# A blocked triangular inverse in three groups of heads instead of two, with the matrix engine's order skewed by one group

### Which function is being tuned?

```python
def step(state, inp):
    r_t, w_t, k_t, v_t, kk_t, a_t = inp
    sa = jnp.einsum('bhvk,bhk->bhv', state, kk_t)
    state = (state * w_t[:, :, None, :]
             - sa[..., None] * (kk_t * a_t)[:, :, None, :]
             + v_t[..., None] * k_t[:, :, None, :])
    return state, jnp.einsum('bhvk,bhk->bhv', state, r_t)
_, y = lax.scan(step, state0, (time_major(r), time_major(decay), ...))
```

### Which lines change?

The eight heads of a turn go in groups of three, three and two. The third PSUM tile is MM, which before held V's products for the chain (LG times V) while the inverse ran; those now stand behind the last level's T, with a wait for the mask of each group. TensorE's order in a level is T of group 0, X of group 2 of the level before, T of group 1, X of group 0, T of group 2, X of group 1. VectorE masks and ScalarE copies three times in a level instead of two. In the fourth turn, `gate_products(1)`, one product of 128x512, stands before T of group 0 and before T of group 2, as it stood before and after the pair of T. What VectorE and ScalarE do between the levels stays where it was in their order.

```diff
-        INV = (ACC[1], TPP)
+        INV = (ACC[1], MM, TPP)
...
+        THIRDS = (range(0, 3), range(3, 6), range(6, 8))
+
+        def inverse(n, turned, rows):
+
+            return INV[n // 3][rows, turned, CHUNK * (n % 3):CHUNK * (n % 3) + CHUNK]
...
                 if (g, t) == (1, 1):
                     mod_sums(l, 2)
 
-                for h in range(2):
-                    if h:
+                for third, group in enumerate(THIRDS):
+                    if third == 1:
                         mod_units(l, unit + in_grams, unit + in_grams + behind_turn)
-                    pe.wait_ge(sem["xt_ready"], c.next("xt_ready"))
-                    if i and h == 0:
+                    if third < 2:
+                        pe.wait_ge(sem["xt_ready"], c.next("xt_ready"))
+                    if i and third == 0:
                         pe.wait_ge(sem["y_done"], c.next("y_done", 2))
-                    for n in range(4):
+                    if third == 1:
+                        pe.wait_ge(sem["lg_ready"], c.next("lg_ready"))
+                    for n in group:
                         for ch, tok in enumerate(CHUNKS):
-                            xt, one = XX[tok, 4 * h + n, 1, :], K_[tok, C_ID64:C_ID64 + CHUNK]
-                            mm(INV[h][tok, 0, CHUNK * n:CHUNK * n + CHUNK], xt, one, start=True, stop=True)
-                            last = mm(INV[h][CHUNKS[1 - ch], 1, CHUNK * n:CHUNK * n + CHUNK], one, xt,
+                            xt, one = XX[tok, n, 1, :], K_[tok, C_ID64:C_ID64 + CHUNK]
+                            mm(inverse(n, 0, tok), xt, one, start=True, stop=True)
+                            last = mm(inverse(n, 1, CHUNKS[1 - ch]), one, xt, start=True, stop=True)
+                    last.then_inc(sem["u_ready"], 1)
+
+                def level_t(third):
+                    pe.wait_ge(sem["x_ready"], c.next("x_ready"))
+                    for n in THIRDS[third]:
+                        for ch, tok in enumerate(CHUNKS):
+                            last = mm(inverse(n, 0, CHUNKS[1 - ch]), LG[tok, n, 0:CHUNK], XX[tok, n, 0, :],
                                       start=True, stop=True)
+                    last.then_inc(sem["t_ready"], 1)
+
+                def level_x(third):
+                    pe.wait_ge(sem["tm_ready"], c.next("tm_ready"))
+                    for n in THIRDS[third]:
+                        for ch, tok in enumerate(CHUNKS):
+                            across = CHUNKS[1 - ch]
+                            xt, tm = XX[across, n, 1, :], TM[across, n, :]
+                            mm(inverse(n, 0, tok), xt, tm, start=True, stop=True)
+                            last = mm(inverse(n, 1, across), tm, xt, start=True, stop=True)
                     last.then_inc(sem["u_ready"], 1)
 
-                pe.wait_ge(sem["lg_ready"], c.next("lg_ready"))
+                for j in range(1, 6):
+                    fill = i == 3 and j > 1
+                    if fill:
+                        gate_products(1)
+                    level_t(0)
+                    if j > 1:
+                        level_x(2)
+                    level_t(1)
+                    if j < 5:
+                        level_x(0)
+                    if fill:
+                        gate_products(1)
+                    level_t(2)
+                    if j < 5:
+                        level_x(1)
                 if (g, t) == (1, 0) or l and (g, t) == (0, 1):
                     pe.wait_ge(sem["v_ready"], c.next("v_ready"))
+                pe.wait_ge(sem["tm_ready"], c.next("tm_ready"))
+                for n in range(8):
+                    for ch, tok in enumerate(CHUNKS):
+                        mm(Y_[n % 2][side(ch, n), place(n)], LG[tok, n, P + CHUNK:P + 2 * CHUNK],
+                           V[tok, t, head(g, n)], start=n < 2, stop=False)
+                pe.wait_ge(sem["tm_ready"], c.next("tm_ready"))
                 for n in range(8):
                     for ch, tok in enumerate(CHUNKS):
                         mm(M[n % 2][side(ch, n), place(n)], LG[tok, n, P:P + CHUNK], V[tok, t, head(g, n)],
                            start=n < 2, stop=False)
-
-                for j in range(1, 6):
-                    for h in range(2):
-                        if i == 3 and j > 1 and h == 0:
-                            gate_products(1)
-                        pe.wait_ge(sem["x_ready"], c.next("x_ready"))
-                        for n in range(4):
-                            for ch, tok in enumerate(CHUNKS):
-                                last = mm(INV[h][CHUNKS[1 - ch], 0, CHUNK * n:CHUNK * n + CHUNK],
-                                          LG[tok, 4 * h + n, 0:CHUNK], XX[tok, 4 * h + n, 0, :], start=True, stop=True)
-                        last.then_inc(sem["t_ready"], 1)
-                    if i == 3 and j > 1:
-                        gate_products(1)
-                    if j == 5:
-                        pe.wait_ge(sem["tm_ready"], c.next("tm_ready"))
-                        for n in range(8):
-                            for ch, tok in enumerate(CHUNKS):
-                                mm(Y_[n % 2][side(ch, n), place(n)], LG[tok, n, P + CHUNK:P + 2 * CHUNK],
-                                   V[tok, t, head(g, n)], start=n < 2, stop=False)
-                        pe.wait_ge(sem["tm_ready"], c.next("tm_ready"))
-                        for n in range(8):
-                            for ch in range(2):
-                                across = CHUNKS[1 - ch]
-                                last = mm(TP[n % 2][side(ch, n), place(n)], TM[across, n, :], XX[across, n, 1, :],
-                                          start=True, stop=True)
-                            if n >= 6:
-                                last.then_inc(sem["u_ready"], 1)
-                        break
-                    for h in range(2):
-                        pe.wait_ge(sem["tm_ready"], c.next("tm_ready"))
-                        for n in range(4):
-                            for ch, tok in enumerate(CHUNKS):
-                                across = CHUNKS[1 - ch]
-                                xt, tm = XX[across, 4 * h + n, 1, :], TM[across, 4 * h + n, :]
-                                mm(INV[h][tok, 0, CHUNK * n:CHUNK * n + CHUNK], xt, tm, start=True, stop=True)
-                                last = mm(INV[h][across, 1, CHUNK * n:CHUNK * n + CHUNK], tm, xt,
-                                          start=True, stop=True)
+                pe.wait_ge(sem["tm_ready"], c.next("tm_ready"))
+                for n in range(8):
+                    for ch in range(2):
+                        across = CHUNKS[1 - ch]
+                        last = mm(TP[n % 2][side(ch, n), place(n)], TM[across, n, :], XX[across, n, 1, :],
+                                  start=True, stop=True)
+                    if n >= 6:
                         last.then_inc(sem["u_ready"], 1)
                 pe.wait_ge(sem["x_ready"], c.next("x_ready", 2))
...
-                for h in range(2):
-                    act.wait_ge(sem["u_ready"], c.next("u_ready"))
-                    act.activation(XX[:, 4 * h:4 * h + 4, :, :].rearrange("p n a x -> p a n x"),
-                                   INV[h][:, :, 0:256].rearrange("p a (n x) -> p a n x", n=4),
-                                   ACT.Copy).then_inc(sem["x_ready"], 1)
-                for j in range(1, 6):
-                    for h in range(2):
+                for j in range(6):
+                    for third, group in enumerate(THIRDS if j < 5 else ()):
                         act.wait_ge(sem["u_ready"], c.next("u_ready"))
-                        if j < 5:
-                            act.activation(XX[:, 4 * h:4 * h + 4, :, :].rearrange("p n a x -> p a n x"),
-                                           INV[h][:, :, 0:256].rearrange("p a (n x) -> p a n x", n=4),
-                                           ACT.Copy).then_inc(sem["x_ready"], 1)
-                        else:
-                            act.activation(XX[:, h:8:2, 1, :],
-                                           TP[h][:, 0:256].rearrange("p (n x) -> p n x", n=4),
-                                           ACT.Copy).then_inc(sem["x_ready"], 1)
+                        act.activation(XX[:, group.start:group.stop, :, :].rearrange("p n a x -> p a n x"),
+                                       INV[third][:, :, 0:CHUNK * len(group)].rearrange("p a (n x) -> p a n x", x=CHUNK),
+                                       ACT.Copy).then_inc(sem["x_ready"], 1)
+                    for h in range(0 if j < 5 else 2):
+                        act.wait_ge(sem["u_ready"], c.next("u_ready"))
+                        act.activation(XX[:, h:8:2, 1, :],
+                                       TP[h][:, 0:256].rearrange("p (n x) -> p n x", n=4),
+                                       ACT.Copy).then_inc(sem["x_ready"], 1)
...
-                    for h in range(2):
```

(5 more changed lines are left out.)

### What did one profiled run look like?

One profiled execution on the slowest core, in us unless ns is written; L12 is line 12 of the kernel. 1 busy time (PEld: TensorE's weight loads), 2 busy tenths in 40 slices (PEclk: granted clock), 3 DMA queues, 4 the chain that ended last, 5 costly groups with the idle time before them and its releaser, 6 DMA issues.

```text
span 2673.3 us, 47835 instructions
## 1 busy us (share of the span) xinstructions
PE 2562.2 (96%) x19427; PEld 2124.8 (79%) x19427; DVE 1678.1 (63%) x1933; ACT 1352.2 (51%) x1584; POOL 59.7 (2%) x96
## 2 busy tenths in 40 slices
PE   7999888999999999889999999988999999998998
PEld 6888567887888888567887888856998998876997
DVE  5555646865545555666765564677776786546774
ACT  5435423644444434434646445465674664456663
POOL 0002000000000002000000000000000000000000
PEclk9999999999999999999999999998999999999999
DMA  5547743544454448643554454401545544552453
GB/s 213 194 181 243 266 154 126 182 184 182 181 203 173 188 164 302 217 159 136 213 191 173 188 195 167 177 29 71 193 176 199 190 175 186 185 173 101 158 186 129
DMA packets 77806, 474.70 MB, mean 178 GB/s; under 512 B 9358, under 2 KB 13564, under 8 KB 27344
## 3 DMA queue, kind: packets, MB, share of 16 engines
q1 hardware_dynamic: 68544, 440.83, 44.9%
q0 software_dynamic: 8240, 30.80, 3.5%
q10 hardware_dynamic: 864, 0.79, 0.1%
HBM read 463.68 MB, written 2.13 MB: 174 GB/s over the span
## 4 chain that ended last, share of the span: by engine, by line
PE 79%; DMA 10%; DVE 5%; ACT 3%; issue 1%; DVEq 1%; ACTq 0%; POOL 0%; SPq 0%; POOLq 0%
PE ACC L495 73%; DMA ADW<-wada 6%; DMA raw<-wstream 4%; PE TP L664 2%; PE MM L495 2%; DVE w_lo L1770 2%; ACT w_hi L1258 1%; PE TP L495 1%; PE TP L1066 1%; DMA PREV<-V 0%; DVE ST L2316 0%; DVE PR L2328 0%; ACT XX L1423 0%; DMA COL<-cols 0%; DMA BIAS<-toe 0%
## 5 line engine op out<-in xcount | busy, mean ns | idle before, releaser
L1770 DVE TENSOR_TENSOR w_lo<-raw,w_hi 128x2048 fp32r<-128x2048 f32 (+2 forms) x371 | 835.9, 2273 | 355.5 <-ACT w_hi L1258 340.4
L1258 ACT ACTIVATE w_hi<-raw 128x2048 fp32r<-128x2048 f32 (+2 forms) x371 | 698.5, 1902 | 409.4 <-DMA raw<-wstream 345.8
L495 PE MATMUL ACC<-w_hi,HA_hi 128*128 128x512 f32 (+2 forms) x1504 | 591.6, 394 | 8.1 <-DVE HA_lo L1842 5.9
L495 PE MATMUL ACC<-w_hi,HA_lo 128*128 128x512 f32 (+2 forms) x1504 | 585.5, 390 | 0.1
L495 PE MATMUL ACC<-w_lo,HA_hi 128*128 128x512 f32 (+2 forms) x1504 | 379.0, 389 | 0.0
L495 PEld LDWEIGHTS ACC<-w_hi,HA_hi 128*128 128x128 f32 x1504 | 284.3, 189 | 69.0 <-issue 10.6
L495 PEld LDWEIGHTS ACC<-w_hi,HA_lo 128*128 128x128 f32 x1504 | 284.6, 189 | 56.6 <-issue 0.3
L495 PEld LDWEIGHTS ACC<-w_lo,HA_hi 128*128 128x128 f32 x1504 | 281.8, 189 | 58.3
L495 PE MATMUL ACC<-HA_hi,w_hi 128*128 128x256 f32 x1056 | 257.3, 284 | 0.0
L495 PE MATMUL ACC<-HA_lo,w_hi 128*128 128x256 f32 x1056 | 257.1, 284 | 0.0
L495 PE MATMUL ACC<-w_hi,FT_hi 128*128 128x512 f32 x616 | 241.3, 392 | 0.0
(11 more groups left out here) (354 smaller groups left out, 3172.0 us busy)
## 6 DMA issues: line engine op xcount, KB each, us to landing
raw<-wstream SPq DMA_DIRECT2D x367, 1024.0 KB, 4.8
ADW<-wada SPq DMA_DIRECT2D x56, 512.0 KB, 3.8
ADW<-wada SPq DMA_DIRECT2D x20, 1024.0 KB, 16.8
BC<-vecs POOLq DMA_DIRECT2D x14, 512.0 KB, 5.7
BIAS<-toe SPq DMA_DIRECT2D x26, 128.0 KB, 2.7
BC<-mod_scr POOLq DMA_DIRECT2D x6, 512.0 KB, 4.8
MU<-mus POOLq DMA_DIRECT2D x2, 1280.0 KB, 11.5
WA<-lora POOLq DMA_DIRECT2D x2, 1024.0 KB, 11.0
```

The costliest lines, as they stand in the source:

```text
L495: return pe.matmul(*a, skip_group_check=True, **k)
L1258: act.activation(w_hi[:, s, 0:w], unit[:, 0:w], ACT.Copy).then_inc(sem["hi_ready"], 1)
L1770: dve.tensor_tensor(w_lo[:, s, 0:w], unit[:, 0:w], w_hi[:, s, 0:w].bitcast(F32), ALU.subtract).then_inc(sem["lo_ready"], 1)
```

### How long did it take before?

| what | value |
|---|---|
| median of three runs | 2674.32 us (2665.09 to 2675.76) |
| the profiled execution | 2675.11 us, span 2673.3 us |
| TensorE busy | 2562.2 us (96%) |
| VectorE busy | 1678.1 us (63%) |
| ScalarE busy | 1352.2 us (51%) |
| chain that ended last | PE 79%, DMA 10%, DVE 5%, ACT 3% |
| VectorE, L2070 (the mask into TM) | 80 instructions, 415 to 426 ns each |
| ScalarE, L1423 (the copy into XX) | 64 instructions, 589 to 609 ns each |

### What did the forecast say?

It took a loop of latencies through three engines as the bound; savings of 0.2 in each first turn, 1.5 and 0.2 in the second turns, against 4.8 lost, gave 2 to 3 us slower: 2677 us, 2664 to 2686 in 8 of 10 cases.

### Faster or slower?

Run time stayed within half a per cent, up by 0.44%.

The changed kernel takes 2678.66 us (median of 10 runs, 2671.28 to 2699.48), the kernel before 2669.70 us (median of 10 runs). The medians lie 9.0 us apart. The ratio on record, worked out from all the runs and not from the two medians, is 1.0044, 95% interval 1.0028 to 1.0061: about 12 us slower, clear of the noise. The text goes by such ratios.

The account below looks back on a forecast made before the run.

Parts of the forecast that it names:

- The sign: Whole kernel: about 2 to 3 us slower, no change by the bound; chance of over 0.5% slower 0.06, over 0.5% faster 0.10.
- the reason given for it: Levels of the inverse: few are bare; token mixing leaves nothing saved, and turns with weight splits get 1.0 to 1.4 us slower.
- A bare level: Level with nothing between its masks: about 2.2 us with three skewed groups, against 2.72 us before.
- one with token mixing: Level with 1.22 us of token mixing between the masks of groups 2 and 0: about 2.7 us, nothing saved.
- The reading of the old level: Old bare level: 2.72 us as the sum of T 0.48, mask 0.42, X 0.74 with tail, copy 0.61 and handovers.
- TensorE's own work in a level: TensorE's issue in a level: about 0.46 for each T and 0.49 for each X, some 1.9 us.
- The estimate for the mask of three heads: VectorE's mask of one smaller group in the new order: about 0.35 us.
- Each of the four turns with splits: Turns with split weights: 1.0 to 1.4 us slower each, as ScalarE's 1.81 delays group 0's copy and VectorE's 2.29 its mask.
- V's products, moved from the front of the inverse to its end: V's products: 0.47 us leaves the front and returns at the end behind shorter waits, about 0.3 lost a turn.
- The first turns of the two layers: First turn of each layer: 0.2 us saved each.
- the second turns: Second turns of the two layers: 1.5 and 0.2 us saved.

### Why was the prediction right in its sign and range, and where its sum was short?

The prediction was about 2 to 3 us slower, 2677 us, with a range of 2664 to 2686. The kernel went from 2669.70 to 2678.66 us, ratio 1.0044 (1.0028 to 1.0061), about 12 us slower. The sign and the reason given for it held; two terms of the sum were too small or missing. That 2677 lies so close to 2678.66 is luck: the forecast of 2 to 3 us was put on 2674.32 us, the median of three runs, where ten runs gave 2669.70, and these 4.6 us make up for most of what the sum was short of.

The main cause is the splitting of streamed weights, which stands between the levels of the inverse in the last two of the four turns of a layer. With the new order in those two turns alone the kernel has the ratio 1.0042 (1.0026 to 1.0058), with it in the other two alone 1.0013 (1.0001 to 1.0024). In those turns the distance of the masks of the first group across the two splits goes from 3.63 and 3.04 us to 4.70 and 4.25. Against levels with nothing between, the splits cost the old order 1.4 us a turn and the new one 4.5, since the new order has no waits left in which VectorE's 4.57 us of splitting could hide.

- **A bare level, with nothing else between its masks, would fall to about 2.2 us, and one with token mixing would stay at 2.7.** Right: 2.22 and 2.77 us. The reading of the old level was less so: 2.72 us were put down to T 0.48, mask, X, copy and handovers, but on the chain of a bare level of 2.62 us T takes 0.68 and the handovers 0.12 in all. TensorE's own work in a level, estimated at 1.9 us, is about 2.2 with three groups, and it is what bounds the bare level now. The estimate for the mask of three heads, 0.35, was 0.36 in the trace, and the three masks of a level take 1.01 us where two took 0.84. The Trainium skill, page "VectorE: DVE Perf Modes", section "The TRN2 errata", gives (N + 151) / 0.96 ns for an fp32 addition of two tensors, measured there for N of 512 and 2048; an estimate by it for these masks is 357, 424 and 291 ns for 192, 256 and 128 elements, and the trace agrees with 0.36, 0.42 and 0.29 us.
- **Each of the four turns with splits would be 1.0 to 1.4 us slower, 4.8 together.** Too small: with the new order in these turns alone the ratio of 1.0042 is about 11 us. Some 7 of them can be read in the inverses, from the turn's first mask of the Gram matrices to the first copy of PM, VectorE's first step behind the inverse. In turns of the second layer that were traced without long pauses the third takes 23.02 us with the old order and 24.57 with the new, the fourth 24.21 and 26.32; so 1.6 and 2.1 us, and some 7 over both layers if the first is taken as the second. (There the old order was traced with pauses only, and the shortest turns differ by 1.1 and 0.8.) The prediction saw that three groups can't be masked back to back, but not that both waits add up: ScalarE's split starts about 1 us later, because the third group's copy stands behind the next level's first T, and VectorE idles 1.2 us ahead of the third mask before its second split.
- **V's products, moved from the front of the inverse to its end, would cost about 0.3 us a turn net.** Near. Without splits between the levels the start gains 0.4 to 0.5 us, and the way from the last mask of the first group to the chain loses between 0.5 (4.03 against 3.50, second turn of the second layer) and 1.2 (4.75 against 3.58, second turn of the first); it is 4.40 against 3.44 where the splits were moved behind the recurrence. In the fourth turn with splits it is 3.52 against 3.13.
- **The first turns of the two layers would save 0.2 us each, the second turns 1.5 and 0.2.** Not seen in the time: with the new order in these turns alone the kernel is 4.6 us slower by the medians (2673.38 against 2668.76 us); some 3 of them go with the lower mean clock, 0.9871 against 0.9884. In the traces the second turn of the first layer takes 20.2 to 23.0 us from the first Gram mask to the first PM in the new order and 21.8 to 22.6 in the old: the shortest ones are 1.5 apart, but pauses in which TensorE waits for nothing that the profile shows are as large. That bare levels are 0.4 us shorter is right, but they are few.
- **TensorE's granted clock was not in the sum.** The runs of the changed kernel have a mean clock of 0.9862, those of the kernel before 0.9884 and 0.9877 in two timings, and over 105 runs of eight kernels a thousandth of mean clock goes with 2.1 us: some 3 to 5 of the 12 us. With TensorE kept busy in the waits at the splits the mean clock was 0.9879 and the ratio 1.0030, while the distances of masks stayed long. That fits a clock which falls with the waits, but the 4 us are within the uncertainty, and one traced fall came behind a pause and one without a split between the levels. What lowers the clock stays open in part.

With the splits and the gate's products moved behind the recurrence in both kernels, the changed one is level with the other (ratios 1.0117 and 1.0109 to the kernel before, each with an interval of some 0.0017 either way). That fits the cause: without splits between the levels the loss is gone. It also shows the limit of the idea here, since the kernel is no faster either, where 5 to 10 us were expected: levels of 2.22 us against 2.62 would save 1.6 us a turn and the earlier start 0.4, but the longer end takes 1.0, and in the traces the four turns as a whole, pauses and half clock in them, are no shorter (90.55 us against 90.41). Putting the splits ahead of the third group's copy and mask shortened the distances to 3.84 and 3.68 us but lengthened the end of the inverse by 1.1, and the time stayed (1.0041).

### What carries over to other kernels?

More groups and a skewed order shorten a loop of latencies only as far as the engines in it are free for it: work that stands between the levels in an engine's program order is met by more, smaller steps, and a long one (here 2.29 us) between the last group of one level and the first of the next is then paid nearly in full (4.5 of 4.57 us), where the slower loop had hidden most of it (1.4 paid). Before such a change, list for each level what else stands in the order of the engines that evict, and what it would cost without the waits. Another place for it is no sure cure: ahead of the third group's copy and mask it gave the same ratio (1.0041), and behind the recurrence both orders were slower and level (1.0117 and 1.0109). Compare the mean granted clock of the runs beside their times.

### What did the runs show of the hardware?

- The time of one and the same kernel goes with TensorE's mean granted clock, 2.1 us for each 0.001 over 105 runs of eight kernels: the 24 runs of the kernel before in its second timing lie between 2664.26 us at 0.991 and 2675.32 us at 0.987, the ten of the changed kernel between 2671.28 us at 0.990 and 2699.48 us at 0.982.
- In the profiled execution of the changed kernel the granted clock fell to 1.2 GHz at 1193.0 us, after TensorE had been busy 0.00, 0.69 and 0.45 us in the three stretches of 1 us before, and again at 1203.4, after a stretch of 1 us with no work at all. The chain of small products behind the second fall took 14.09 us, 1.49 of them a pause, against 9.02 at 2.4 GHz.
- With the new order and the splits moved behind the recurrence the clock fell at 1232.7 us, after 0.48 and 0.59 us of work in two stretches of 1 us, and a level took 3.19 us in place of 2.2.
